# Two transformer blocks on one core: mixer probabilities multiplied by diagonals, head outputs kept turned, experts routed by ranks, first two expert pairs ahead of the loop

**Profiler page.** One profiled execution on the slowest core, in us unless ns is written; L12 is line 12 of the kernel. 1 busy time (PEld: TensorE's weight loads), 2 busy tenths in 40 slices (PEclk: granted clock), 3 DMA queues, 4 the chain that ended last, 5 costly groups with the idle time before them and its releaser, 6 DMA issues.

```text
span 1673.5 us, 22371 instructions
## 1 busy us (share of the span) xinstructions
PE 1590.7 (95%) x9359; PEld 1237.3 (74%) x9359; DVE 939.6 (56%) x1374; ACT 654.3 (39%) x960; POOL 27.1 (2%) x89
## 2 busy tenths in 40 slices
PE   5999999989999899999999999999999999999998
PEld 1998655454545377687888899978768878889986
DVE  3876676642222465556675566545466567556653
ACT  2543411111111243556545544335265744543441
POOL 1000010100000000000000000000000000000000
PEclk9999999999999999999999999999999999999999
DMA  9555519979999943333345355545424235435551
GB/s 309 189 186 201 202 52 332 386 289 414 411 423 381 353 142 129 102 137 109 133 152 180 123 192 172 191 154 192 154 76 152 101 130 191 157 130 185 202 181 71
DMA packets 153155, 333.33 MB, mean 199 GB/s; under 512 B 17764, under 2 KB 69222, under 8 KB 140774
## 3 DMA queue, kind: packets, MB, share of 16 engines
q1 hardware_dynamic: 147504, 326.94, 53.9%
q10 hardware_dynamic: 5558, 5.06, 0.9%
HBM read 330.94 MB, written 1.05 MB: 198 GB/s over the span
## 4 chain that ended last, share of the span: by engine, by line
PE 81%; DVE 9%; DMA 4%; ACT 4%; issue 1%; POOL 0%; ACTq 0%; POOLq 0%; DVEq 0%; SPq 0%
PE ps_g L737 19%; PE ps_g L718 15%; PE ps_g L1142 6%; PE ps_g L1282 6%; PE ps_s L1538 4%; PE ps_p L1538 3%; PE ps_o L785 3%; PE ps_g L878 3%; DVE ring_r L2314 2%; PE ps_p L718 2%; PE ps_o L1171 2%; DMA ring<-in_w_mod_dram 1%; PE ps_x L1171 1%; PE ps_p L775 1%; DMA arena<-in_w_up_dram 1%
## 5 line engine op out<-in xcount | busy, mean ns | idle before, releaser
L2314 DVE TENSOR_TENSOR ring_r<-ring,late_w 128x4096 fp32r<-128x4096 f32 (+1 forms) x50 | 216.9, 4339 | 153.3 <-ACT late_w L1876 153.3
L1876 ACT ACTIVATE late_w<-ring 128x4096 fp32r<-128x4096 f32 (+1 forms) x50 | 178.2, 3563 | 126.7 <-PE ps_p L1538 42.8
L737 PE MATMUL ps_g<-hf_high,ring_r 128*128 128x256 f32 x640 | 179.0, 280 | 0.0
L737 PE MATMUL ps_g<-hf_high,late_w 128*128 128x256 f32 x576 | 162.1, 281 | 0.0
L737 PE MATMUL ps_g<-h_t_r,late_w 128*128 128x256 f32 x576 | 161.3, 280 | 0.0
L737 PEld LDWEIGHTS ps_g<-hf_high,ring_r 128*128 128x128 f32 x640 | 122.0, 191 | 0.0
L737 PEld LDWEIGHTS ps_g<-h_t_r,late_w 128*128 128x128 f32 x576 | 108.6, 189 | 0.0
L737 PEld LDWEIGHTS ps_g<-hf_high,late_w 128*128 128x128 f32 x576 | 108.1, 188 | 0.0
L1900 ACT ACTIVATE arena<-arena,neg_max 128x256 f32<-128x256 f32 (+1 forms) x160 | 71.5, 450 | 40.9 <-DVE neg_max L2369 40.9
L1142 PE MATMUL ps_g<-arena 128*64 128x512 f32 x288 | 83.9, 592 | 0.0
L718 PE MATMUL ps_g<-early_w,first_low 128*128 128x512 f32 (+1 forms) x176 | 68.7, 390 | 3.8 <-ACT arena L1862 1.8
(11 more groups left out here) (697 smaller groups left out, 3707.1 us busy)
## 6 DMA issues: line engine op xcount, KB each, us to landing
ring<-in_w_in_dram SPq DMA_DIRECT2D x31, 2048.0 KB, 7.8
ring<-in_w_gate_up_dram SPq DMA_DIRECT2D x44, 1024.0 KB, 7.3
arena<-in_w_down_dram SPq DMA_DIRECT2D x16, 2048.0 KB, 13.1
ring<-in_w_mod_dram SPq DMA_DIRECT2D x10, 2048.0 KB, 11.0
ring<-in_w_down_dram SPq DMA_DIRECT2D x10, 2048.0 KB, 7.9
arena<-in_w_gate_dram SPq DMA_DIRECT2D x16, 1024.0 KB, 13.4
arena<-in_w_up_dram SPq DMA_DIRECT2D x8, 2048.0 KB, 16.1
ring<-in_w_gate_dram SPq DMA_DIRECT2D x8, 2048.0 KB, 14.2
```

The lines of the kernel that those rows point to most:

```text
L737: ins = pe.matmul(b.ap[:, (f % 2) * SEQ:(f % 2 + 1) * SEQ], a[:, k, f * P:(f + 1) * P], x[:, k, :], start=k == 0 and i == 0, stop=k == nk ...
L1876: act.activation(high_of(name, rnd)[:, 0:n], ring[:, slot, 0:n], ACT.Copy).then_inc(high_ready.sem, 1)
L2314: dve.tensor_tensor(ring_r[:, slot, 0:n], ring[:, slot, 0:n], high_of(name, rnd)[:, 0:n].bitcast(F32), ALU.subtract).then_inc(low_ready.se ...
```

**Timings so far.**

| what | value |
|---|---|
| median of 3 runs | 1679.89 us (1679.36 to 1680.49) |
| the profiled execution | 1675.22 us, span 1673.5 us |
| TensorE busy | 1590.7 us, 95% of the span |
| VectorE, ScalarE, GpSimd busy | 939.6, 654.3, 27.1 us |
| TensorE busy from 690 to 815 us (mixer of the first layer) | 119.36 of 125.00 us |
| TensorE busy from 325 to 356 us (routing) | 25.56 of 31.00 us, granted clock 0.94 |
| DMA share from 356 to 580 us (experts) | 0.96, 393 GB/s |

**Task.**

```python
def masked_probs(s, mask, sink=None):
    s = jnp.where(mask, s, -jnp.inf)
    m = jnp.max(s, axis=-1, keepdims=True)
    if sink is not None:
        m = jnp.maximum(m, sink)
    m = jnp.where(jnp.isfinite(m), m, 0.0)
    e = jnp.exp(s - m)
    denom = jnp.sum(e, axis=-1, keepdims=True)
    if sink is not None:
        denom = denom + jnp.exp(sink - m)
    return e / jnp.where(denom > 0, denom, 1.0)
...
        return (g[..., 0:1] * o_cmp.reshape(B, QUERY_BLOCK, H, d)
                + g[..., 1:2] * o_sel.reshape(B, QUERY_BLOCK, H, d)
                + g[..., 2:3] * o_win)
...
        merged = (g[:, :, 0] * (o_a @ w_br_a[l])
                  + g[:, :, 1] * (o_b @ w_br_b[l])
                  + g[:, :, 2] * (o_c @ w_br_c[l]))
        x = x + merged @ w_out[l]
```

**Change tried.** The mixers' probabilities are no longer transposed and their outputs no longer scaled: GpSimd makes a diagonal of each head's factor (reciprocal of the sum, times the gate), and TensorE multiplies the probabilities with it, which turns and scales them at once. The output is formed turned, heads on the partitions, with the values as weights, two heads in the two halves of the array; the transposes after the mixers go. Routing compares all logits with one another and picks by rank. One of the two late modulation products comes after the gather, and the first two expert pairs stand ahead of the loop, so that the count of rounds is read after them.

```diff
 def mixer_turn(n):
-                        turn_probs("layer", step, l)
+                        pe.wait_ge(probs.sem, probs.at("layer", tag, l))
+                        pe.wait_ge(diag_ready, len(WEIGHED) * l + WEIGHED.index(step) + 1)
+                        claim(PT, tag, l)
+                        for i in range(4):
+                            for b in range(kbs):
+                                ins = pe.matmul(p4[:, i, b, :], scores[:, n % 2, i, b * P:(b + 1) * P], diag[:, i, :], start=True, stop=True)
+                        ins.then_inc(PT.full, 1)
...
+                def turned_output(step, v):
+                    claim(O, tag, l)
+                    pe.wait_ge(PT.free, PT.nth("layer", tag, l))
+                    for c in range(2):
+                        for b in range(kbs):
+                            for half in range(2):
+                                ins = pe.matmul(O.ap[half * HD:(half + 1) * HD, c * P:(c + 1) * P], v(2 * c + half, b), probs_t[:, 2 * c + half, b, :],
+                                                start=b == 0, stop=b == kbs - 1)
...
-                    turn_rows(f"o{name}", [lambda tb, k=k, s=src: s[:, tb, k * P:(k + 1) * P] for k in range(KF)], l)
...
-                for name in "ab":
-                    turned("layer", f"o{name}", 2, l)
+                for i, name in enumerate("ab"):
+                    pe.wait_ge(heads_low_ready, 6 * l + 2 * i + 2)
                     product_wide("layer", f"br{name}", (o_high[name], o_low[name]), l)
...
 GpSimd
+                                pool.wait_ge(inverse_ready, len(WEIGHED) * l + WEIGHED.index(step) + 1)
+                                if step != WEIGHED[0]:
+                                    before = WEIGHED[WEIGHED.index(step) - 1]
+                                    pool.wait_ge(PT.full, PT.nth("layer", step_tag(before), l))
+                                pool.tensor_tensor(diag, ident[:, :].unsqueeze(1).broadcast_to([P, 4, P]),
+                                                   rden[:, n % 2, 0:4].unsqueeze(2).broadcast_to([P, 4, P]), ALU.mult).then_inc(diag_ready, 1)
...
 ScalarE, after the mixers
-                    turned_high(f"o{name}", KF, o_high[name], l)
+                    act.wait_ge(O.free, O.nth("layer", step_tag(last), l))
+                    for r in range(2):
+                        act.activation(o_high[name][:, 2 * r:2 * r + 2, :], heads_t[name][:, 2 * r:2 * r + 2, :], ACT.Copy).then_inc(x_high.sem, 1)
...
 VectorE, routing
-            first_best(rt[:, :, 0:N_GROUPS], 2, 8)
...
-            first_best(small(9), 10, 13)
...
-            first_best(small(14), 11, 15)
+            for op, over_groups, over_experts in ((ALU.is_gt, group_beats, beats), (ALU.is_equal, group_ties, ties)):
+                v = rt[:, :, 0:N_GROUPS]
+                st.done(dve.tensor_tensor(square(over_groups), each_row(v), each_column(v), op))
+                for tb in range(TB):
+                    v = of_experts(tb)
+                    st.done(dve.tensor_tensor(over_experts[:, tb].rearrange("p g (a b) -> p g a b", b=PER_GROUP), each_row(v), each_column(v), op))
...
+            do(dve.scalar_tensor_tensor(grouped(picked[:, :, :]), grouped(rank[:, :, :]), 1.5, chosen, ALU.is_lt, ALU.mult))
+            dve.sem_inc(picked_ready, 1)
...
 VectorE, mixers
+                mixer_inverse(0)
                 for n, step in enumerate(MIXER_STEPS):
-                    if step[0] == "cmp":
-                        total_blocks(n, step)
+                    if n + 1 < len(MIXER_STEPS):
+                        mixer_inverse(n + 1)
                     if n + 2 < len(MIXER_STEPS):
                         mixer_mask(n + 2)
                     mixer_finish(n)
...
 TensorE, experts
             gather(0, "taken")
-            pe.wait_ge(rounds_ready, 1)
-            n_pairs = pe.value_load(rounds_i[0:1, 1:2], min_val=PAIRS, max_val=PAIRS * ROUNDS)
+            modulation(MOD_LATE[1])
...
-            with pe.Fori(0, last_even, 2) as q:
+            even_and_odd(0)
+            pe.wait_ge(rounds_ready, 1)
+            last_even = pe.value_load(rounds_i[0:1, 3:4], min_val=PAIRS - 2, max_val=PAIRS * ROUNDS - 2)
+            for b in EXPERT_BANKS:
+                b.again()
+            with pe.Fori(2, last_even, 2) as q:
                 even_and_odd(q)
```

More of the change, by code:

```diff
@@ L404, in two_blocks @@
         alpha_ident = view(at + 5 * D + 192, 1, P)
+        at_beats = at + 5 * D + 384
+        beats, ties = (view(at_beats + i * SEQ // 2, TB, N_GROUPS, PER_GROUP ** 2) for i in range(2))
+        group_beats, group_ties = (view(at_beats + SEQ + i * 32, TB, N_GROUPS * N_GROUPS) for i in range(2))
+        rank, hot_first, hot_second, of_group = (view(at_beats + SEQ + 64 + i * 32, TB, N_EXPERTS) for i in range(4))
+        group_rank, before = view(at_beats + SEQ + 192, TB, N_GROUPS), view(at_beats + SEQ + 208, PER_GROUP, PER_GROUP)
         at += 6 * D
@@ L459, in two_blocks @@
         cmp_blk = arena[:, at + 2112:at + 3136].rearrange("p (v j n) -> p v j n", v=2, j=16)
-        cmp_tmp = arena[:, at + 3136:at + 3136 + HALF].rearrange("p (h d) -> p h d", d=HD)
-        o_a, o_b, o_c = (view(at + 1024 * i, TB, HALF) for i in range(3))
+        diag = arena[:, at + 3136:at + 3136 + HALF].rearrange("p (i n) -> p i n", n=P)
+        o_a = view(at, TB, HALF)
+        heads_t = {name: view(at + 1024 * i, KF, SEQ) for i, name in enumerate("abc")}
         lat_t = view(at + 1024, 5, SEQ)
@@ L627, in two_blocks @@
         g_col_ready, last_used = sem("g_col_ready"), sem("last_used")
+        inverse_ready, blocks_scaled, heads_low_ready = sem("inverse_ready"), sem("blocks_scaled"), sem("heads_low_ready")
+        diag_ready = sem("diag_ready")
+        WEIGHED = [step for step in MIXER_STEPS if step[0] != "cmp"]
         bg_tanhed, cmp_tanhed = sem("bg_tanhed"), sem("cmp_tanhed")
@@ L1072, in _ @@
                 product_rows("first", "route", "route", h_t, route_w, KD, 0, N_GROUPS + N_EXPERTS, last=tb == 1, blocks=(tb,))
+            claim(X, "slot_row")
+            upto, ones = tri[:, 0:P], tri[:, P:SEQ]
+            pe.matmul(X.ap[:, 0:SLOT_TOKENS], ones, tri[:, 0:SLOT_TOKENS], start=True, stop=True).then_inc(X.full, 1)
             residual(1)
-            for i in MOD_LATE:
-                modulation(i)
             pe.wait_ge(picked_ready, 1)
             claim(X, "places")
-            upto, ones = tri[:, 0:P], tri[:, P:SEQ]
             pe.matmul(X.ap[:, 0:16], upto, picked[:, 0, :], start=True, stop=True)
             pe.matmul(X.ap[:, 16:32], ones, picked[:, 0, :], start=True, stop=False)
[L1081 to L1085, removed]
+            pe.matmul(X.ap[:, 16:32], upto, picked[:, 1, :], start=False, stop=True).then_inc(X.full, 1)
+            claim(G0, "loads")
+            pe.matmul(G0.ap[:, 0:16], ones, picked[:, 0, :], start=True, stop=False)
+            pe.matmul(G0.ap[:, 0:16], ones, picked[:, 1, :], start=False, stop=True).then_inc(G0.full, 1)
+            modulation(MOD_LATE[0])
             def gather(q, name="taken"):
@@ L1114, in _ @@
             gather(0, "taken")
-            pe.wait_ge(rounds_ready, 1)
-            n_pairs = pe.value_load(rounds_i[0:1, 1:2], min_val=PAIRS, max_val=PAIRS * ROUNDS)
+            modulation(MOD_LATE[1])
+            end()
+            begin("mid")
             for b in EXPERT_BANKS:
@@ L1131, in weights_of @@
                     return up_w[e]
-                for b in (MO, MX):
-                    pe.wait_ge(b.free, q * 2 + 1)
+                first = isinstance(q, int) and q == 0
                 claim(M0, "gate", q)
-                claim(M1, "up", q)
                 halves = [slice(e * SLOT_TOKENS, (e + 1) * SLOT_TOKENS) for e in range(2)]
@@ L1140, in expert_pair @@
                     for k in range(KD):
+                        if kind and k == 0:
+                            claim(M1, "up", q)
+                        if kind == 0 and k % 4 == 0:
+                            y = (MO, MX)[k // 4]
+                            pe.wait_ge(y.free, y.nth("start", "taken") if first else q * 2 + 1)
                         for lanes, w in zip(halves, both_w):
@@ L1309, in mixer_turn @@
                     if step[0] != "cmp":
-                        turn_probs("layer", step, l)
+                        tag, kbs = step_tag(step), keys_of(step) // P
+                        p4 = PT.ap[:, :].rearrange("p (i b n) -> p i b n", i=4, b=2)
+                        pe.wait_ge(probs.sem, probs.at("layer", tag, l))
[5 more added lines that the diff above has]
+                        ins.then_inc(PT.full, 1)
                         return
-                    pe.wait_ge(probs.sem, probs.at("layer", step_tag(step), l))
+                    pe.wait_ge(blocks_scaled, len(CMP_STEPS) * l + CMP_STEPS.index(step) + 1)
                     claim(PT, step_tag(step), l)
                     pe.transpose(PT.ap[:, 0:P], scores[:, n % 2, 0, 0:P], ident[:, :]).then_inc(PT.full, 1)
```

(151 more changed lines are left out.)

46 lines of the change are left out of this document (26 added, 20 removed).

**Estimate beforehand.** The prediction took TensorE to bound the kernel where the mixer change acts. Gains of 2 us (mixer steps), 5 (mixer ends) and 2.5 (routing) summed to about 9.5 us less, 1670 us, range 1658 to 1686.

**After the run.** Slower: a run takes 0.92% more time than it did.

The changed kernel takes 1696.11 us (median of 6 runs, 1692.89 to 1700.1) against 1680.19 us before: the ratio is 1.0092, 95% interval 1.0076 to 1.0107, so about 15.5 us slower. It was forecast at 1670 us, 1658 to 1686. Its profiled execution took 1695.7 us, with a span of 1693.6 us.

A forecast was written before the change was run, and what follows sets the result against it.

The forecast's parts named there:

- made one step ahead, with some 3 us of slack, so I charge nothing: Mixer steps: reciprocal and GpSimd diagonal are ready a step early, some 3 us of slack, so no cost charged.
- Turning: Mixer probabilities, products with a diagonal replacing transposes: about 0.9 us more in a two-block step, half that in a one-block step.
- Outputs: Mixer outputs formed turned, array halves alternating: near 57 ns a record, 0.9 us a step, 1.0 us less.
- Mixer end: Last output to first branch product: head rows no longer transposed, gain 2.6 us a layer, 5 in all.
- Routing: Last logits to first expert product: ranks and round count off the path save 3.5 us, of which 2.5 kept.
- The other side: Mixer steps: halves do not overlap, outputs stay 1.9 us, turns cost 21 us against 7 gained: 1693 us; slower 0.20.

**Why the prediction was wrong: the wait for the diagonal.**

The kernel became 15.5 us slower (ratio 1.0092, 1.0076 to 1.0107), where 9.5 us less had been forecast. The main cause is that TensorE waits for the diagonal: without diagonals, and with the scaling left out, the same products took 1679.25 us, 16.5 us less. With the mixers of before put back and the rest of the change kept the kernel took 1677.21 us, 3.4 us less than before. So the mixers lose 19 us and the rest gains a little.

**The step that failed: "made one step ahead, with some 3 us of slack, so I charge nothing".** The forecast took the reciprocal and the diagonal to be ready well before TensorE turns the probabilities. Diagonals and wait cost 16.5 us, the largest term, which had been set to 0. In a step in the middle the slack is real: the diagonal that is used at 724.69 is done at 721.11. The forecast did not ask what stands ahead of the reciprocal in VectorE's queue in every step. At the first step of a layer that is the mask of the second step, at the last the split of a branch weight (4.42 us, from 810.74; the reciprocal follows at 815.08). TensorE then stood 2.85 and 2.81 us in the first layer. In the kernel before the scaling was late there too (at 808.65, behind a split that began at 804.12), but it came after the product, and TensorE's next output at 810.10 shows no wait. With those two operations moved behind the reciprocals, and nothing else changed, the kernel took 1685.44 us: 10.6 of the 16.5 us came back, and the recorded wait fell from 12.5 to 5.0 us. The 5.9 us that did not come back are close to the 5.0 us of wait that were left. The Trainium skill, page "DVE: scalar operands, raw-bit mode, write accounting and state across instructions", section "Flops that outlive an instruction", calls VectorE's queue "one in-order queue". The trace agrees, with the reciprocal starting only as the 4.42 us end.

A wait can also cost more than its own length. After the last wait of the second layer the granted clock was 0.51, about the lower of its two levels (1.2 of 2.4 GHz), and from the start of the product with the diagonal to the next product it was 3.36 us (1364.80 to 1368.16). The same distance in the first layer was 1.78 us (816.47 to 818.25): there a wait as long, 2.81 us, was followed by a granted clock of 1.00. Over the mixers and branch products of the second layer the granted clock was 0.97, and 1.00 both without diagonals and with the two operations moved.

**Turning: right in kind, a little low.** Products against a diagonal in place of transposes were priced at 0.9 us more in a step of two blocks of keys; it is 1.01 us (0.97 to 1.98), and 0.55 us for one block.

**Outputs: the mechanism right, the gain too high.** The halves of the array do overlap: 16 records of 128 columns take 1.02 us, against 1.73 us before. In a one-block step it is 0.59 us against 0.84. The Trainium skill, page "TensorEngine Tiling (Array Packing)", section "Theoretical Speedup", has up to 2x for a dimension of at most 64. The two forms here differ in more than that, with 64 wide weights and 128 columns against 128 and 64, and the output is 1.7 times as fast in a two-block step and 1.4 times in a one-block step. But the forecast took 1.9 us as the time of the old outputs, the length of the group, when the distance to the next start is 1.73 us, and it counted 0.9 us for the new, which are 1.02 us. A gain of 1.0 and 0.5 us was really 0.71 and 0.25 us. This is the second term that failed, by its size: turning and output together cost 0.30 us in each of the 32 steps, about 10 us more, where 2 us less had been forecast.

**Mixer end: right as far as it went.** From the last output to the first branch product it is 3.4 us less (3.61 against 7.04), of which the output itself is 0.7; that leaves 2.7, and the forecast had 2.6. TensorE now stands idle for 2.5 us there, for the copies and differences, and in the profiled execution of the changed kernel the granted clock behind that wait was 0.60 (824.80 to 828.60), where the kernel before had 1.00 from 812 to 853 us. By an estimate from these figures that takes 1.5 of the 2.7 us back, which the forecast did not count.

**Routing: right.** Ranks and the count off the path brought the first expert product 3.8 us nearer to the last logits (10.15 against 13.95), where 3.5 had been forecast. With the mixers of before put back 3.4 us of it remain (1.2 to 5.5); 2.5 had been forecast.

**The other side** was put at 1693 us, close to the time that came, but by another way: halves that do not overlap, which the 1.02 us refute. That its number came near is luck.

**The sum.** About 10 us more work in the steps and 16.5 us for the wait, less 5.4 us at the two mixer ends and 3.4 us in the routing, make some 17 us, against 15.5 us measured; what the clock took at the mixer ends is not in this sum.

**How work and wait combine.** With real transposes and no diagonals, and the scaling left out, the kernel took 11.8 us less than before (7.2 to 16.5 by its interval); the dearer products take 10.8 us of that, and the wait then 16.5 us. Put the other way round, the wait takes 9.3 us and the products 18.0 us. The order of the two is a choice, their sum of 27.3 us is not. By the distances above, real transposes save 25 us of TensorE's work in the 32 steps; neither 18.0 nor 10.8 us is all of it. The traces show where part of the rest went. Beside the wait for the diagonal, that wait grew from 12.5 to 15.4 us, and the granted clock over the mixers was 0.97 in both layers, where the changed kernel had 0.99 in the first and 0.97 in the second: some 3 us, by an estimate from these clocks and lengths of 185 to 196 us. Without it, the wait for the masks grew from 1.7 to 4.6 us, and around its two longest the granted clock was 0.77 over 15 us and 0.72 over 12 us, where it was 1.00 with products and no diagonals: some 7 us by the same estimate. What is left of the 25 us in the second case stays open.

**What to carry to other kernels.**

When a factor is moved from behind a product to ahead of it, its whole producer chain moves onto the path of the engine that waits: write down, for every step and not only for a middle one, what stands ahead of the producer in its engine's queue. Price a group by the distance to the next start on that engine, not by its length, on both sides of the comparison. And a wait is read with the granted clock behind it, since the work that follows may run at the lower level.

**What was not expected of the hardware.**

An fp32 transpose of 128x128 costs TensorE 0.12 us in a row (8 in 0.97 us), an ordinary fp32 product of the same size twice that (8 in 1.98 us, two records each). A GpSimd product of 128x512 fp32 took 1.04 us, every one of the 32 (1038 to 1042 ns), and VectorE's operations beside it kept their lengths: the causal mask of two blocks (128x1024) took 1218 ns in the mean of six in the first layer of the changed kernel, and 1220 ns before.
